# The order of a unit's matmuls: one pass through the depth, alternating between the banks of its two row halves

## The chip, the core and the metric

One NeuronCore of one Trainium2 chip runs the whole program. The metric is device time in microseconds (us) for one execution. Before the change the median of three runs is 1981.53 us (1979.35 to 1982.78).

## What is computed

The reference is one step of a decoder layer for 512 prompt rows and 8 sample rows, 520 rows that share all weights. Cut to what matters here:

```
h = x @ w_in + b_in                       # (520 x 2048) @ (2048 x 9752): pool, q, kv, gates
a = (y_pool * silu(z_pool)) @ w_up_pool   # (520 x 1024) @ (1024 x 2048)
b = (o_nsa  * silu(z_nsa))  @ w_up_nsa    # (520 x 1024) @ (1024 x 2048)
out = layer_norm(ALPHA * x + (sig(g_A) * a + sig(g_B) * b) @ w_out)
```

Between these stand causal pooling, compression of cached keys and values, and attention. The large products are float32 and are made of three products each: an operand is split into a high and a low part in the float32r format, and high x high, low x high and high x low are added up.

## The kernel before

The engines are programmed by hand, each with its own instruction list, and meet through semaphores; nothing but those lists and the semaphores sets the order. Transposed activations lie in `xh` and `xl` (high and low part, 128 partitions x 16 depth steps x 520 rows), in `yh`, `yl`, `yh2`, `yl2` for the two up-projections (8 depth steps).

A **unit** is one tile of 128 output columns for all 520 rows. Its weights, up to 16 depth steps of 128 x 128, are loaded to `wst`, split by ScalarE into `wh` (`split_hi`, L547) and by VectorE into `wl` (`split_lo`, L552), in two buffers `b`. TensorE computes the tile into two PSUM banks, one for each half of 260 rows: banks 0 and 1 for b = 0, banks 2 and 3 for b = 1. `unit` (L554) issues three matmuls of 128 x 128 weights and 260 columns at each depth step `k` and half: L564 (`wh`, high rows), L565 (`wh`, low rows), L566 (`wl`, high rows). It lists all depth steps of the first half and after them all of the second half. It waits once, at its head, for the split weights (`w_lo`, L557) and for both banks to be free (`evac`, L558), and signals once, on its last matmul (`w_used`, L568). The readers of the banks wait for that one signal: `out_tile` (L1008), `silu_tile`, `merge`, `out_h`.

Many units are issued in equal parts, four or eight, with work of other stages between them: page transposes (L643), key transposes (L859), value products (L928). A part is a slice of the unit's list. The stages in order: 16 units of merge gates beside the compression of the cache; 21 units of q, k, v and gates (L675 to L678); attention of the prompt, where `half_unit` (L570, not `unit`) makes the other 16 merge-gate tiles, each half by itself into bank 2 or 3; 8 units of pooling input, 8 of its gate, 8 of the attention's gate; 32 short units of 8 depth steps for the up-projections (L961 to L964); 16 units of the output projection (L976 to L983).

Of the kernel before, what the change touches and what calls it, by code (L numbers as in the profile page):

```python
# [35 lines left out]
HALF = ROWS // 2  # L36
# [28 lines left out]
def build(nc, x_prompt, x_sample, cache_cmp_k, cache_cmp_v, cache_slc_k, cache_slc_v, cache_win_k,  # L65
# [5 lines left out]
    with ExitStack() as ctx:  # L71
# [3 lines left out]
        def sb(name, shape, dt=F32):  # L75
            return ctx.enter_context(nc.sbuf_tensor(name, shape, dt))
# [31 lines left out]
        wh = sb("wh", [P, 2, KD, P], F32R)  # L108
        wl = sb("wl", [P, 2, KD, P], F32R)
# [430 lines left out]
        halves = (slice(0, HALF), slice(HALF, ROWS))  # L540
# [13 lines left out]
        def unit(pe, b, n, passes, banks, part=0, parts=1):  # L554

            if part == 0:
                pe.wait_ge(w_lo[b], n + 1)  # L557
                pe.wait_ge(evac[b], n + 1)  # L558
            work = [(bank, rows, at) for bank, rows in zip(banks, halves) for at in range(len(passes))]
            each = len(work) // parts  # L560
            for bank, rows, at in work[part * each:(part + 1) * each]:
                k, hi, lo = passes[at]
                end = at == len(passes) - 1
                pe.matmul(bank[:, 0:HALF], wh[:, b, k, :], hi[:, rows], start=(at == 0), stop=False)  # L564
                pe.matmul(bank[:, 0:HALF], wh[:, b, k, :], lo[:, rows], start=False, stop=False)  # L565
                last = pe.matmul(bank[:, 0:HALF], wl[:, b, k, :], hi[:, rows], start=False, stop=end)  # L566
            if part == parts - 1:
                last.then_inc(w_used[b], 1)  # L568

# [23 lines left out]
        def _(pe):  # L593
# [44 lines left out]
            def compress_sequence(kv, r, par, new_w1=False):  # L638
                n = r * 2 + (kv * NB + par)
                fill = r + kv * 4  # L640
                for slot in range(4):
                    turn_pages(n, slot)
                    unit(pe, par, fill, x_passes, banks_of[par], 2 * slot, 8)  # L643
                    if slot < 3:
                        unit(pe, par, fill, x_passes, banks_of[par], 2 * slot + 1, 8)
                if new_w1:
                    bias_of_pe(kv)
                for half in range(2):
                    pe.wait_ge(t_evac[half], n * 4 + 5)
                for j in range(CB):  # L650
                    last = pe.matmul(pb[6][:, 0:P], w1[:, j, :], xt[:, par, j, :],  # L651
                                     start=(j == 0), stop=(j == CB - 1))
                last.then_inc(acc_ready, 1)
                unit(pe, par, fill, x_passes, banks_of[par], 7, 8)
                pe.wait_ge(s1_ready, n + 1)
                pe.wait_ge(c2_evac, n + 1)
                if new_w1:
                    pe.wait_ge(step, 4 + 2 * kv)
                if kv == 0:
                    last = pe.matmul(pb[7][:, 0:P], w2[:, 0, :], s1, start=True, stop=True)  # L660
                else:
                    for h in range(NKV):
                        last = pe.matmul(pb[7][0:NBLK, h * HD:(h + 1) * HD], s1[:, h * NBLK:(h + 1) * NBLK],
                                         w2[:, 1, :], start=True, stop=True)
                last.then_inc(c2_ready, 1)
# [1065 lines left out]
```

## Time and profile before

| | before |
|---|---|
| median of three runs | 1981.53 us |
| profiled execution | 1976.47 us |
| span of the profiled execution, first to last instruction | 1975.0 us |
| PE busy | 1868.6 us, 95% |
| mean granted TensorE clock | 0.952 of full speed |
| matmuls of `unit` (L564 to L566) | 8928 of 15028 |

The columns of a row in the lists of instructions are the start in us, the length in us, the engine, the line, the operation, output and inputs, and shapes. Matmuls overlap on their way through the engine, so the length of a row is not what it costs; the distance from one start to the next is. PEld is the loading of weights, which runs beside the matmuls.

### The profile page before, as it was taken

The numbers are of one execution on the slowest core, as the hardware profiler recorded it, in microseconds if no ns is written. First come the engines' busy times: TensorE is split into PE (matmuls) and PEld (weight loads), VectorE is DVE, ScalarE is ACT, GpSimd is POOL, SyncE is SP. The second block draws the span as 40 slices with busy tenths as digits, with TensorE's granted clock in tenths as the row PEclk, the third lists the DMA queues.
The fourth block names the chain that finished last, engine by engine and source line by source line (L and its number), as shares of the span: only waits on it lengthen the run. The fifth ranks groups of instructions, "written<-read, shape, count | busy, mean of one in ns | idle before, by whom it ended". The sixth has DMA issues, their size and how long they took to land.

```text
span 1975.0 us, 38171 instructions
## 1 busy us (share of the span) xinstructions
PE 1868.6 (95%) x15028; PEld 1832.5 (93%) x15028; DVE 677.1 (34%) x1041; ACT 521.2 (26%) x814; POOL 72.7 (4%) x123
## 2 busy tenths in 40 slices
PE   5999999999999989999999999999999999989991
PEld 5999999999999989989988999999989999989991
DVE  3133222331122044444432222254434444423336
ACT  3233223332222133333321222111122333322210
POOL 0000000000000010000000000000000000000002
PEclk8899979999999979999997999879999999999996
DMA  8355635444543262222234554256544345573312
GB/s 250 102 156 149 176 103 155 138 144 137 160 137 89 82 168 64 80 69 66 80 118 120 152 144 128 67 160 181 170 119 123 104 137 144 145 236 85 85 42 86
DMA packets 326690, 249.27 MB, mean 126 GB/s; under 512 B 12629, under 2 KB 313115, under 8 KB 325050
## 3 DMA queue, kind: packets, MB, share of 16 engines
q1 hardware_dynamic: 317994, 213.67, 38.5%
q0 software_dynamic: 8624, 34.61, 5.4%
q8 instruction: 49, 0.80, 0.2%
q14 instruction: 23, 0.19, 0.0%
HBM read 230.03 MB, written 27.03 MB: 130 GB/s over the span
## 4 chain that ended last, share of the span: by engine, by line
PE 47%; issue 12%; DVE 2%; DVEq 1%; ACT 1%; POOLq 0%; DMA 0%; POOL 0%; ACTq 0%; PEldq 0%; PEld 0%
PE bank L564 9%; PE bank L565 9%; PE bank L566 9%; PE bank L914 4%; PE bank L581 3%; PE bank L580 3%; PE bank L582 3%; PE bank L766 2%; PE bank L750 1%; DVE xn L1701 1%; PE bank L736 1%; PE bank L738 1%; PE bank L952 1%; DVEq L1700 0%; PE bank L728 0%
## 5 line engine op out<-in xcount | busy, mean ns | idle before, releaser
L564 PE MATMUL bank<-xh,wh 128*128 128x260 f32 x2464 | 715.6, 290 | 7.4 <-DVE xl L1650 5.0
L565 PE MATMUL bank<-xl,wh 128*128 128x260 f32 x2464 | 701.0, 284 | 0.0
L566 PE MATMUL bank<-xh,wl 128*128 128x260 f32 x2464 | 699.7, 284 | 0.0
L564 PEld LDWEIGHTS bank<-xh,wh 128*128 128x128 f32 x2464 | 469.8, 191 | 8.5 <-DVE xl L1650 5.2
L565 PEld LDWEIGHTS bank<-xl,wh 128*128 128x128 f32 x2464 | 469.3, 190 | 0.0
L566 PEld LDWEIGHTS bank<-xh,wl 128*128 128x128 f32 x2464 | 469.1, 190 | 0.0
L552 DVE TENSOR_TENSOR wl<-wst,wh 128x2048 fp32r<-128x2048 f32 (+1 forms) x125 | 252.2, 2018 | 469.2 <-ACT wh L547 446.9
L547 ACT ACTIVATE wh<-wst 128x2048 fp32r<-128x2048 f32 (+1 forms) x125 | 212.2, 1697 | 142.2 <-PE bank L566 85.6
L580 PE MATMUL bank<-xh,wh 128*128 128x260 f32 x512 | 155.2, 303 | 0.0
L581 PE MATMUL bank<-xl,wh 128*128 128x260 f32 x512 | 145.3, 284 | 0.0
L582 PE MATMUL bank<-xh,wl 128*128 128x260 f32 x512 | 145.0, 283 | 0.0
L565 PE MATMUL bank<-yl,wh 128*128 128x260 f32 x512 | 144.4, 282 | 0.0
L566 PE MATMUL bank<-yh,wl 128*128 128x260 f32 x512 | 144.3, 282 | 0.0
L564 PE MATMUL bank<-yh,wh 128*128 128x260 f32 x512 | 144.3, 282 | 0.0
L651 PE MATMUL bank<-xt,w 128*128 128x128 f32 x1024 | 123.3, 283 | 0.0
L651 PEld LDWEIGHTS bank<-xt,w 128*128 128x128 f32 x1024 | 120.8, 199 | 0.2
L580 PEld LDWEIGHTS bank<-xh,wh 128*128 128x128 f32 x512 | 97.3, 190 | 3.1 <-issue 1.9
L581 PEld LDWEIGHTS bank<-xl,wh 128*128 128x128 f32 x512 | 97.2, 190 | 3.1 <-issue 1.9
L538 ACT ACTIVATE xt<-bank 128x512 f32<-128x512 f32 x64 | 70.3, 1099 | 110.3 <-PE bank L625 110.2
L582 PEld LDWEIGHTS bank<-xh,wl 128*128 128x128 f32 x512 | 97.2, 190 | 0.0
L537 DVE COPY xt<-bank 128x512 f32<-128x512 f32 x64 | 68.6, 1072 | 82.8 <-PE bank L625 82.8
L566 PEld LDWEIGHTS bank<-yh,wl 128*128 128x128 f32 x512 | 96.4, 188 | 0.0
(280 smaller groups left out, 1900.8 us busy)
## 6 DMA issues: line engine op xcount, KB each, us to landing
wst<-in_w_in SPq DMA_DIRECT2D x77, 1024.0 KB, 5.7
stage<-in_cache_cmp_k SPq DMA_DIRECT2D x128, 128.0 KB, 2.2
stage<-in_cache_cmp_v SPq DMA_DIRECT2D x128, 128.0 KB, 2.1
stage<-in_cache_slc_k SPq DMA_DIRECT2D x128, 128.0 KB
stage<-in_cache_slc_v SPq DMA_DIRECT2D x128, 128.0 KB
wst<-in_w_out SPq DMA_DIRECT2D x16, 1024.0 KB, 6.0
merge_gates<-sig POOLq DMA_DIRECT2D x32, 260.0 KB, 2.3
sig<-merge_gates POOLq DMA_DIRECT2D x32, 260.0 KB, 2.9
```

The source lines that it names most:

```text
L537: return eng.tensor_copy(dst, src)
L538: return eng.activation(dst, src, ACT.Copy)
L547: act.activation(wh[:, b, 0:k], wst[:, b, 0:k], ACT.Copy).then_inc(w_hi[b], 1)
L552: dve.tensor_tensor(wl[:, b, 0:k], wst[:, b, 0:k], wh[:, b, 0:k].bitcast(F32), ALU.subtract).then_inc(w_lo[b], 1)
L564: pe.matmul(bank[:, 0:HALF], wh[:, b, k, :], hi[:, rows], start=(at == 0), stop=False)
L565: pe.matmul(bank[:, 0:HALF], wh[:, b, k, :], lo[:, rows], start=False, stop=False)
L566: last = pe.matmul(bank[:, 0:HALF], wl[:, b, k, :], hi[:, rows], start=False, stop=end)
L580: pe.matmul(bank, wh[:, b, k, :], xh[:, k, rows], start=(k == 0), stop=False)
L581: pe.matmul(bank, wh[:, b, k, :], xl[:, k, rows], start=False, stop=False)
L582: last = pe.matmul(bank, wl[:, b, k, :], xh[:, k, rows], start=False, stop=(k == KD - 1))
L651: last = pe.matmul(pb[6][:, 0:P], w1[:, j, :], xt[:, par, j, :], start=(j == 0), stop=(j == CB - 1))
L914: last = pe.matmul(pb[4 + h][:, 0:G], stage8[:, slot, g, h * HD:(h + 1) * HD], rhs(h, at + g), start=(at + g == 0), stop=(at + g == n - 1))
```

## The change

Only the loop in `unit` changes. A part is now a slice of depth steps; at each step the three kinds of matmul are issued in turn, and each kind for the first half and right after it for the second half. The number of matmuls, their operands, the waits at the head and the signal on the last matmul stay. Lines behind it move down by two; in the changed kernel the three kinds stand at L564, L566 and L568.

```
             if part == 0:
                 pe.wait_ge(w_lo[b], n + 1)
                 pe.wait_ge(evac[b], n + 1)
-            work = [(bank, rows, at) for bank, rows in zip(banks, halves) for at in range(len(passes))]
-            each = len(work) // parts
-            for bank, rows, at in work[part * each:(part + 1) * each]:
+            each = len(passes) // parts
+            for at in range(part * each, (part + 1) * each):
                 k, hi, lo = passes[at]
                 end = at == len(passes) - 1
-                pe.matmul(bank[:, 0:HALF], wh[:, b, k, :], hi[:, rows], start=(at == 0), stop=False)
-                pe.matmul(bank[:, 0:HALF], wh[:, b, k, :], lo[:, rows], start=False, stop=False)
-                last = pe.matmul(bank[:, 0:HALF], wl[:, b, k, :], hi[:, rows], start=False, stop=end)
+                for bank, rows in zip(banks, halves):
+                    pe.matmul(bank[:, 0:HALF], wh[:, b, k, :], hi[:, rows], start=(at == 0), stop=False)
+                for bank, rows in zip(banks, halves):
+                    pe.matmul(bank[:, 0:HALF], wh[:, b, k, :], lo[:, rows], start=False, stop=False)
+                for bank, rows in zip(banks, halves):
+                    last = pe.matmul(bank[:, 0:HALF], wl[:, b, k, :], hi[:, rows], start=False, stop=end)
             if part == parts - 1:
                 last.then_inc(w_used[b], 1)
```

On TensorE, in the first up-projection unit, the rows around the middle of the unit before the change are these (a row is the line, the operation, the output's bank and its inputs, the shape):

```order
L565 MATMUL bank0<-yl,wh 128x260
L566 MATMUL bank0<-yh,wl 128x260
L564 MATMUL bank1<-yh,wh 128x260
L565 MATMUL bank1<-yl,wh 128x260
L566 MATMUL bank1<-yh,wl 128x260
L564 MATMUL bank1<-yh,wh 128x260
```

and at the same place now:

```order
L568 MATMUL bank0<-yh,wl 128x260
L568 MATMUL bank1<-yh,wl 128x260
L564 MATMUL bank0<-yh,wh 128x260
L564 MATMUL bank1<-yh,wh 128x260
L566 MATMUL bank0<-yl,wh 128x260
L566 MATMUL bank1<-yl,wh 128x260
```

Where the output changed its bank once in the 48 matmuls of this unit, it now changes at every matmul, and equal weights stand in neighbouring matmuls four times (`wh`) and two times (`wl`) in a row instead of two times and once.

On TensorE, in the first unit beside the compression of the cache, the first part before the change begins behind eight transposes of pages (`stage`, into banks 4 and 5):

```order
L625 MATMUL bank5<-ident,stage 128x128 x4
L564 MATMUL bank0<-xh,wh 128x260
L565 MATMUL bank0<-xl,wh 128x260
L566 MATMUL bank0<-xh,wl 128x260
L564 MATMUL bank0<-xh,wh 128x260
L565 MATMUL bank0<-xl,wh 128x260
```

and now:

```order
L627 MATMUL bank5<-ident,stage 128x128 x4
L564 MATMUL bank0<-xh,wh 128x260
L564 MATMUL bank1<-xh,wh 128x260
L566 MATMUL bank0<-xl,wh 128x260
L566 MATMUL bank1<-xl,wh 128x260
L568 MATMUL bank0<-xh,wl 128x260
```

A part of this unit still has twelve matmuls; it holds two depth steps of both halves where it held four depth steps of one half, and the transposes stand in the same places.

## Rows read from the trace of the kernel before

**Rows 1.** The page, busy time of each engine, share of the span, instructions:

```profile
PE 1868.6 (95%) x15028; PEld 1832.5 (93%) x15028; DVE 677.1 (34%) x1041; ACT 521.2 (26%) x814; POOL 72.7 (4%) x123
```

**Rows 2.** The page, costliest groups: busy us, mean ns of one, idle before:

```profile
L564 PE MATMUL bank<-xh,wh 128*128 128x260 f32 x2464 | 715.6, 290 | 7.4 <-DVE xl L1650 5.0
...
L564 PEld LDWEIGHTS bank<-xh,wh 128*128 128x128 f32 x2464 | 469.8, 191 | 8.5 <-DVE xl L1650 5.2
L565 PEld LDWEIGHTS bank<-xl,wh 128*128 128x128 f32 x2464 | 469.3, 190 | 0.0
...
L564 PE MATMUL bank<-yh,wh 128*128 128x260 f32 x512 | 144.3, 282 | 0.0
```

**Rows 3.** Stretches by engine, then granted clock, DMA share, GB/s:

```profile
520.00:680.00 160.00, 160.00 (x1342) 160.00 (x1341) 29.80 (x13) 35.29 (x41) 0.00 (x0) 1.00 0.38 109
1552.00:1735.00 183.00, 183.00 (x1537) 183.00 (x1536) 84.34 (x128) 64.38 (x82) 16.67 (x31) 1.00 0.50 140
```

**Rows 4.** Instructions in order of time, PE, a unit of q, k, v:

```profile
519.68 0.28 PE L564 MATMUL bank<-xh,wh 128*128 128x260 f32 x1
...
525.18 0.29 PE L565 MATMUL bank<-xl,wh 128*128 128x260 f32 x1
525.31 0.28 PE L566 MATMUL bank<-xh,wl 128*128 128x260 f32 x1
525.43 0.28 PE L564 MATMUL bank<-xh,wh 128*128 128x260 f32 x1
...
528.53 0.28 PE L566 MATMUL bank<-xh,wl 128*128 128x260 f32 x1
528.64 0.28 PE L564 MATMUL bank<-xh,wh 128*128 128x260 f32 x1
...
531.03 0.28 PE L566 MATMUL bank<-xh,wl 128*128 128x260 f32 x1
531.14 0.28 PE L564 MATMUL bank<-xh,wh 128*128 128x260 f32 x1
```

**Rows 5.** The same view, last of 14 such units, middle:

```profile
674.38 0.28 PE L566 MATMUL bank<-xh,wl 128*128 128x260 f32 x1
674.50 0.28 PE L564 MATMUL bank<-xh,wh 128*128 128x260 f32 x1
```

**Rows 6.** The same view, up-projection, middle of the first and last of 32:

```profile
1554.72 0.28 PE L566 MATMUL bank<-yh,wl 128*128 128x260 f32 x1
1554.84 0.28 PE L564 MATMUL bank<-yh,wh 128*128 128x260 f32 x1
...
1732.25 0.28 PE L566 MATMUL bank<-yh,wl 128*128 128x260 f32 x1
1732.37 0.28 PE L564 MATMUL bank<-yh,wh 128*128 128x260 f32 x1
```

**Rows 7.** The same view, attention, 23 matmuls of a half unit, one bank:

```profile
984.86 0.28 PE L581 MATMUL bank<-xl,wh 128*128 128x260 f32 x1
...
987.50 0.28 PE L582 MATMUL bank<-xh,wl 128*128 128x260 f32 x1
```

**Rows 8.** The same view, at half clock, nine neighbours of one bank:

```profile
1317.02 0.42 PE L564 MATMUL bank<-xh,wh 128*128 128x260 f32 x1
...
1318.75 0.42 PE L566 MATMUL bank<-xh,wl 128*128 128x260 f32 x1
```

**Rows 9.** The same view, the pooling's 48 matmuls and what follows:

```profile
1461.08 10.79 PE L952 MATMUL bank<-u,stage 128*128 128x260 f32 x48 [2.77 <-DVE u L1611]
1471.51 0.47 PE L564 MATMUL bank<-xh,wh 128*128 128x260 f32 x1
```

**Rows 10.** Who waited for whom, longest on PE: us in total, times, longest:

```profile
PE bank L625 <- DVE xt L537: 15.7, 2, 8.1
...
PE bank L564 <- DVE xl L1650: 5.0, 1, 5.0
```

## The prediction

> **What bounds the kernel now.** I read the busy times first. TensorE is busy for 1868.6 us of the 1975.0 us span, and no other engine for more than 677.1 us [rows 1]. The list of waits agrees: the longest entry of TensorE is 15.7 us over two waits, and the only long wait ahead of a unit is one of 5.0 us for `xl`, at the head of the output projection [rows 10]. So the time is the number of matmuls times the distance from one start to the next, and the change can gain or lose only in that distance.
>
> The distance comes next. The groups give 2464 + 512 matmuls to each of the three kinds, 8928 in all, and the loading of weights is counted as often as the matmuls, for L565 too, whose weights L564 has just used [rows 2]. In the stretch of q, k, v units 1342 matmuls have a part in 160 us, at the full granted clock; some two of them began before it, which leaves about 119.4 ns for one. The up-projections, 1537 in 183 us, give 119.2 to 119.3 ns [rows 3]. One unit by its starts: 519.68 to 531.14 us, 11.46 us for 96 matmuls, 119.4 ns; its first half takes 5.75 us, 119.8 ns each, its second 5.71 us, 119.0 ns [rows 4]. So the changed loop holds 8928 x 119.4 ns = 1066 us, more than half of the span, with no gap in it.
>
> What is in 119.4 ns? At half the clock (1.2 GHz) nine neighbours in one bank start from 1317.02 to 1318.75 us, eight distances of 216.3 ns: 260 columns at one column in a cycle are 216.7 ns. At that clock nothing is added [rows 8]. At the full clock, 2.4 GHz, 260 columns would be 108.3 ns, so 11.1 ns stand beside the columns. Whether the change moves these 11.1 ns is the question.
>
> **The change part by part.**
>
> *What stays.* Matmuls, weight loads, waits at a unit's head and the one signal on its last matmul are the same in number and place. No wait is added. The second bank is first written at the unit's second matmul, where that was at its middle; the wait at the head covers both banks already, and the banks 0 to 3 have no other writer while units run. The first bank is complete almost half a unit later (48 x 119 ns = 5.7 us). That costs nothing, because its readers wait for the unit's last matmul in either order. A part of a split unit has as many matmuls as before, so transposes, key scores and value products keep their places, and with them the releases of page and key buffers and the transfers that follow. Cost of all this: nothing; its cover is that one signal, and there would be a price only if a reader waited for the first half alone.
>
> *The change of bank, added about 8700 times.* A unit of 96 changed bank once inside and once at its edge; it will change at every matmul. The trace has the price of one change. Inside a q, k, v unit the start behind the change follows 0.12 us after the one ahead (525.31, 525.43); over 14 such units, of which the first and the last are shown, the mean is 121.7 ns [rows 4, 5]. In the 32 up-projection units it is 119.1 ns (first and last shown, 0.12 us each) [rows 6]. At the unit's edge, 531.03 to 531.14, the mean over 14 is 117.5 ns [rows 4]. Against 119.4 ns a change of bank therefore costs between -1.9 and +2.3 ns. Neighbours inside one bank scatter more than that, from 114 to 126 ns (the two ends, 0.11 us behind 528.53 and 0.13 us behind 525.18 in the shown unit [rows 4]), in the same pattern in each unit whichever pair of banks it uses; so I read the scatter as one of the operands' places, and the cost of the bank as 0. The bounds are 8928 x -1.9 ns = -17 us and 8928 x 2.3 ns = +21 us.
>
> *The bank no longer written twice running.* If the 11.1 ns were what a matmul pays for adding to the bank that the one ahead of it is still filling, the first matmul in the other bank would start about 11 ns sooner. Its 117.5 to 121.7 ns show no such thing. Two more rows speak against it. Half units that never change bank go at 2.64 us for 22 distances, 120.0 ns [rows 7], no more than 0.6 ns above the units that do. And the pooling's matmuls of 260 columns, in float32, add to one bank four times running and take 1471.51 - 1461.08 = 10.43 us for 48, 217 ns; at two cycles for a column that would be 216.7 ns, so there adding to the same bank is free [rows 9].
>
> *Equal weights more often in a row.* Weights are loaded once for each matmul today although L565 repeats those of L564 [rows 2]; I see no reason for that to change. The distance behind L564, where the weights stay, is 119.3 ns on average in the 14 units, and behind L565, where they change, 119.7 ns (first and last unit [rows 4, 5]). Cost 0.
>
> *Other neighbours for the reads.* While a matmul reads its rows, the next one's weights are loaded. Of six such pairs at a depth step four stay. Low rows of the first half beside `wl` and high rows of the first half beside the next `wh` go, 119.8 ns each on average in those units. In their place come low rows of the first half beside `wh` and high rows beside `wl`, which no row shows. The six kinds lie between 118.7 and 120.0 ns, so I bound the two new ones by these: (6 x 119.4 - 2 x 119.8 + 2 x 118.7) / 6 = 119.0 and, with 120.0, 119.5 ns. That is -0.4 to +0.1 ns on each, -3.3 to +0.6 us over 8928; I take the middle, about -1 us.
>
> *The sum.* -1 us, against a profiled execution of 1976.47 us; that lies 5.06 us under the median of the runs, 1981.53 us, so the forecast for the median is 1980.5 us. A comparison of this kernel can tell about 0.2%, 4 us, from no change; that is 0.45 ns on each of 8928 matmuls.
>
> **The rivals.**
>
> *Slower: a change of bank costs 2.3 ns.* Mechanism and place: each matmul of a unit, at the full clock, where it starts writing to another bank. For it speaks the middle of the q, k, v units, 121.7 ns; against it the two other kinds of change, 119.1 and 117.5 ns, on the other side of the mean. Price 8928 x 2.3 ns = 20.5 us: 2002 us. It decides the sign from 0.45 ns.
>
> *Slower: the clock.* The stretches that change bank once in 24 and once in 48 matmuls both had the full clock throughout [rows 3], so changes alone don't lower it there. The mechanism would be short gaps at each change, after which the clock falls to half; at 216.3 instead of 119.4 ns a fiftieth of the matmuls would cost 179 x 97 ns = 17 us: 1999 us. The Trainium skill speaks for it (TensorE: Matmul & The Clock Gate, "A second HAM failure mode: psum-queue depth-cycling"): a kernel that cycled through PSUM banks in each iteration had its clock swing between the levels. No run here shows that.
>
> *Faster: the 11.1 ns are of the bank after all* and vanish in alternation that lasts. 8928 x 11.1 ns = 99 us: 1882 us. The rows against it are above. The Trainium skill (same page, "Back-to-back issue gap") gives a lone matmul N / 2.4 + 2.5 ns, 110.8 ns here as an estimate, without a term for the bank; by that (119.4 - 110.8) x 8928 = 77 us would be open to some gain. The trace has no matmul of these that comes so close behind another.
>
> *Faster: the change does more than reorder*, that is, neighbours with equal weights load them once. Half of the matmuls would fall to 108.3 ns: 4464 x 11.1 ns = 50 us, 1932 us. Against it stand the weight loads of L565 [rows 2].
>
> *Faster or slower by the reads.* If the new pairs lie outside the kinds seen, for instance at the ends of the single scatter, 114 to 126 ns, a third of the distances would move by -5.4 to +6.6 ns: -16 to +20 us. I hold a gain of 4 to 10 us for the likelier, since the rows of the second half now follow those of the first without a jump, and the second half is the faster one.
>
> **How the numbers follow.** Forecast, within 4 us of the median: 0.66. Bank change dearer: 0.09. Clock: 0.02. Reads: 0.10 faster, 0.05 slower. Bank effect: 0.05. Weights once: 0.03. So faster 0.18, within 0.2% 0.66, slower 0.16. The range 1972 to 1990 takes in the forecast, the bounds of the reads up to 9 us and the lower half of the bank's price; it leaves out the two large gains, the clock and the far ends of the bank and the reads, together under 0.2.
>
> **What would show it.** In the profile after, the same stretch of q, k, v units should hold 1342 matmuls in 160 us, give or take 4, and the 96 matmuls of a unit 11.46 us; the half units, which the change leaves alone, stay at 120.0 ns; as many weight loads as matmuls; the clock at 1.00 in both stretches. A distance of 121 to 122 ns at every matmul would show a price of the bank, alternating long and short distances one of the reads, and 108 to 111 ns that the bank had held the matmuls back. I am wrong if the time leaves 1977.5 to 1985.5 us with the distance moved by over 0.45 ns.

## The result

The changed kernel takes 1984.54 us (median of 14 runs, 1980.88 to 1988.38), the kernel before 1980.63 us in the same comparison (median of 14, 1976.54 to 1984.52). The ratio is 1.0021 with a 95% interval of 1.0011 to 1.0031: slower by about 4 us. The forecast was 1980.5 us, 1 us faster than before, with 1972 to 1990 as its range. The time lies in the range, and on the other side of no change.

The profiled execution of the changed kernel took 1987.03 us, 10.6 us more than that of before. The page, busy time of each engine, its share of the span and the instructions, of the changed kernel:

```profile
PE 1883.6 (95%) x15028; PEld 1847.0 (93%) x15028; DVE 677.1 (34%) x1041; ACT 521.4 (26%) x814; POOL 72.9 (4%) x123
```

Against [rows 1] the instructions are equal in number and the other engines equally busy; TensorE is busy for 15.0 us longer. The costliest groups of the page (busy us, mean ns of one, idle time before) show the same loads of weights as [rows 2], one for each matmul, though equal weights now stand in neighbouring matmuls:

```profile
L564 PE MATMUL bank<-xh,wh 128*128 128x260 f32 x2464 | 516.8, 291 | 7.4 <-DVE xl L1652 5.0
...
L564 PEld LDWEIGHTS bank<-xh,wh 128*128 128x128 f32 x2464 | 384.2, 191 | 8.6 <-DVE xl L1652 5.2
L566 PEld LDWEIGHTS bank<-xl,wh 128*128 128x128 f32 x2464 | 384.6, 191 | 0.0
```

The busy time of such a group is that of its rows' union, so it shrinks where two rows of one group overlap; it is no gain. Nor did a wait appear. The longest entries of TensorE in the list of waits (us in total, times, longest us) are those of [rows 10], two lines further down in the code, the first with 13.3 us for 15.7:

```profile
PE bank L627 <- DVE xt L537: 13.3, 2, 7.5
...
PE bank L564 <- DVE xl L1652: 5.0, 1, 5.0
```

What changed is the distance from start to start. Stretches by engine (length, busy time and count of PE, PEld, DVE, ACT, POOL, then the granted clock, DMA share and GB/s), q, k, v units and up-projections of the changed kernel:

```profile
520.00:680.00 160.00, 160.00 (x1334) 160.00 (x1334) 29.80 (x13) 35.31 (x41) 0.00 (x0) 1.00 0.38 111
...
1560.00:1720.00 160.00, 160.00 (x1334) 160.00 (x1334) 72.91 (x112) 55.62 (x72) 15.11 (x28) 1.00 0.47 135
```

Before, the first stretch held 1342 [rows 3]; the second one, of the kernel before, in the same view:

```profile
1560.00:1720.00 160.00, 160.00 (x1344) 160.00 (x1343) 72.47 (x113) 55.03 (x70) 14.76 (x28) 1.00 0.49 138
```

Eight and ten matmuls fewer in 160 us, at the full granted clock (1.00) in both. In the instructions in order of time, one unit of q, k, v of the changed kernel (start, length, engine, line, operation; the view joins the two halves' matmuls of a line as x2) takes 5.77 us for its first 48 matmuls and as much for its last 48, 120.2 ns each. In [rows 4] the first and the last 48 had 119.8 and 119.0; there they were the two halves of the rows, here they are the first and the last eight depth steps:

```profile
497.58 0.40 PE L564 MATMUL bank<-xh,wh 128*128 128x260 f32 x2
...
503.35 0.40 PE L564 MATMUL bank<-xh,wh 128*128 128x260 f32 x2
...
509.12 0.40 PE L564 MATMUL bank<-xh,wh 128*128 128x260 f32 x2
```

**Where the time went.** This is the mean distance in ns from each matmul of `unit` to the next start on the engine, at the full clock (distances under 140 ns, so without gaps and without the half clock), by stage:

| stage | before | after |
|---|---|---|
| 21 units of q, k, v, gates | 119.45 | 120.13 |
| 32 up-projection units | 119.31 | 120.14 |
| 8 units, gate of the attention | 119.51 | 120.03 |
| 16 units in parts beside the compression | 120.12 | 119.91 |
| 8 units of pooling input, 8 of its gate | 119.60, 119.87 | 119.37, 119.95 |
| 16 units of the output projection | 119.84 | 119.90 |
| all | 119.65 | 119.97 |

0.32 ns on some 8620 such distances are 2.7 us. They come from the three stages at the head of the table, whose units run one behind the other without work of other stages (the uninterrupted units, below), 0.5 to 0.8 ns each; the others gain or lose 0.2 ns at the most. The 2.7 us lie inside the 2 to 6 us of the interval. They are a count from one profile of each kernel; the timed runs are too coarse to confirm them, as the last experiments show.

The rest of the 10.6 us between the two profiled executions goes with the clock. At half the clock (1.2 GHz) stood 193 us of the one and 216 us of the other; 23 us more at 216.3 ns for 120 ns would cost up to 10 us, an estimate for an engine that is busy throughout. One place, in the attention, in the view of stretches, the kernel before and then the changed one:

```profile
1038.00:1044.00 6.00, 4.79 (x25) 4.40 (x26) 0.98 (x4) 0.00 (x0) 0.00 (x0) 0.67 0.00 0
1044.00:1050.00 6.00, 5.30 (x24) 4.84 (x25) 1.25 (x3) 0.60 (x1) 0.68 (x2) 0.50 0.24 68
1050.00:1056.00 6.00, 5.10 (x46) 5.01 (x44) 3.42 (x3) 2.99 (x3) 2.38 (x2) 0.97 0.61 168
```

```profile
1038.00:1044.00 6.00, 3.78 (x32) 3.57 (x30) 4.30 (x7) 0.00 (x0) 1.26 (x1) 1.00 0.24 72
1044.00:1050.00 6.00, 5.83 (x28) 5.16 (x28) 0.09 (x1) 0.00 (x0) 0.00 (x0) 0.53 0.00 0
...
1068.00:1074.00 6.00, 6.00 (x29) 6.00 (x30) 0.00 (x0) 0.30 (x2) 0.00 (x0) 0.50 0.92 250
```

In both TensorE stands idle for 1 to 2 us and the granted clock falls to half; before, it was back after some 10 us (and fell for another 10 us at 1057 us), afterwards only after 34. This moves from run to run too: over the 14 runs of the changed kernel the mean granted clock was 0.945 at 1988.38 us and 0.949 at 1980.88 us. Two single profiles cannot tell whether the change has a part in it; the timed runs that close the experiments bear on that and leave it open.

### The profile page after: what moved, and what is told of

Read it like the earlier page. It is cut to its first block, busy times and chain, and to the rows that moved or that the text cites. A ratio compares the mean times of both kernels' runs of the same rounds, so it can differ in the third digit from the quotient of the medians.

```text
span 1985.5 us, 38171 instructions
## 1 busy us (share of the span) xinstructions
PE 1883.6 (95%) x15028; PEld 1847.0 (93%) x15028; DVE 677.1 (34%) x1041; ACT 521.4 (26%) x814; POOL 72.9 (4%) x123
## 4 chain that ended last, share of the span: by engine, by line
PE 47%; issue 12%; DVE 2%; DVEq 1%; ACT 1%; POOLq 0%; DMA 0%; POOL 0%; ACTq 0%; PEldq 0%; PEld 0%
PE bank L564 9%; PE bank L568 9%; PE bank L566 9%; PE bank L916 4%; PE bank L583 3%; PE bank L582 3%; PE bank L584 3%; PE bank L768 2%; PE bank L752 1%; DVE xn L1703 1%; PE bank L738 1%; PE bank L740 1%; PE bank L954 1%; DVEq L1702 0%; PE bank L730 0%
## 5 line engine op out<-in xcount | busy, mean ns | idle before, releaser
L564 PE MATMUL bank<-xh,wh 128*128 128x260 f32 x2464 | 516.8, 291 | 7.4 <-DVE xl L1652 5.0
L568 PE MATMUL bank<-xh,wl 128*128 128x260 f32 x2464 | 500.4, 285 | 0.0
L566 PE MATMUL bank<-xl,wh 128*128 128x260 f32 x2464 | 499.7, 285 | 0.0
L564 PEld LDWEIGHTS bank<-xh,wh 128*128 128x128 f32 x2464 | 384.2, 191 | 8.6 <-DVE xl L1652 5.2
L566 PEld LDWEIGHTS bank<-xl,wh 128*128 128x128 f32 x2464 | 384.6, 191 | 0.0
L568 PEld LDWEIGHTS bank<-xh,wl 128*128 128x128 f32 x2464 | 383.9, 191 | 0.0
L582 PE MATMUL bank<-xh,wh 128*128 128x260 f32 x512 | 155.5, 304 | 0.0
L583 PE MATMUL bank<-xl,wh 128*128 128x260 f32 x512 | 145.7, 285 | 0.0
L584 PE MATMUL bank<-xh,wl 128*128 128x260 f32 x512 | 145.4, 284 | 0.0
L568 PE MATMUL bank<-yh,wl 128*128 128x260 f32 x512 | 103.2, 283 | 0.0
L566 PE MATMUL bank<-yl,wh 128*128 128x260 f32 x512 | 103.0, 283 | 0.0
L564 PE MATMUL bank<-yh,wh 128*128 128x260 f32 x512 | 103.0, 282 | 0.0
L582 PEld LDWEIGHTS bank<-xh,wh 128*128 128x128 f32 x512 | 97.6, 191 | 3.1 <-issue 1.9
L583 PEld LDWEIGHTS bank<-xl,wh 128*128 128x128 f32 x512 | 97.4, 190 | 3.1 <-issue 1.9
L584 PEld LDWEIGHTS bank<-xh,wl 128*128 128x128 f32 x512 | 97.6, 191 | 0.0
L627 PE MATMUL bank<-ident,stage 128*128 128x128 f32 x512 | 69.5, 280 | 18.0 <-DVE xt L537 13.3
```

What stands on the lines that cost most here:

```text
L582: pe.matmul(bank, wh[:, b, k, :], xh[:, k, rows], start=(k == 0), stop=False)
L583: pe.matmul(bank, wh[:, b, k, :], xl[:, k, rows], start=False, stop=False)
L584: last = pe.matmul(bank, wl[:, b, k, :], xh[:, k, rows], start=False, stop=(k == KD - 1))
L627: last = pe.transpose(pb[4 + half][:, (h * 2 + g) * P:(h * 2 + g + 1) * P], stage[:, slot, half * 2 + g, h * HD:(h + 1) * HD], ident[:, :])
```

## The experiments

Three things differ between the two orders: how often the bank changes, beside which matmul weights are loaded, and in which turn the rows are read. The theories were that the price lies with the bank, with the pairs of rows and weights, or with the reads of rows alone. Each kernel is read by its distances in the same two places, "q, k, v" and "up" below; the kernel before has 119.45 and 119.31 there, the changed one 120.13 and 120.14. The row shown for each is the stretch from 1560 to 1720 us, all up-projections at the full clock, columns as above; the count falls as the distance rises.

### Bank and reads apart

**e1_banks_only** has the order of before; only the bank alternates.

```
-            work = [(bank, rows, at) for bank, rows in zip(banks, halves) for at in range(len(passes))]
+            work = [(rows, at, j) for rows in halves for at in range(len(passes)) for j in range(3)]
...
+                last = pe.matmul(banks[i % 2][:, 0:HALF], (wh if j < 2 else wl)[:, b, k, :], (lo if j == 1 else hi)[:, rows],
+                                 start=(i < 2), stop=(i >= len(work) - 2))
```

> The order of before (all depth steps of the first half, then of the second, so the reads are those of before), but the output changes its bank at every matmul, as in the changed kernel. The two banks of a unit then hold mixed sums: the products are not those of the reference. Theory 'bank': writing to another bank each time is what lengthened the distance from 119.4 to 120.1 ns, so q, k, v units show 120.1 ns here. Theory 'reads': the distance belongs to the order in which rows and weights are read, so it stays 119.4 to 119.5 ns and the time is that of before, within 0.2%.

**e2_reads_only** has the order of the changed kernel, but writes the first half of the list to one bank and the second to the other, one change of bank in a unit.

```
-                for bank, rows in zip(banks, halves):
-                    pe.matmul(bank[:, 0:HALF], wh[:, b, k, :], hi[:, rows], start=(at == 0), stop=False)
...
+                half = 2 * i // len(work)
+                last = pe.matmul(banks[half][:, 0:HALF], (wh if j < 2 else wl)[:, b, k, :], (lo if j == 1 else hi)[:, rows],
...
```

> The order of reads of the changed kernel (each depth step once, the rows of the two halves in turn), but the first half of a unit's matmuls goes to its first bank and the second half to its second, one change of bank in the unit, as before. The sums in the banks are mixed: the products are not those of the reference. Theory 'bank': 119.4 ns. Theory 'reads': 120.1 ns in the q, k, v units, and the same series of distances, period eight depth steps, as in the changed kernel.

**e3_halves_in_step** stands halfway: at each depth step the three kinds of the first half, then the three of the second, so the bank changes at every third matmul.

```
-            work = [(bank, rows, at) for bank, rows in zip(banks, halves) for at in range(len(passes))]
+            work = [(bank, rows, at) for at in range(len(passes)) for bank, rows in zip(banks, halves)]
```

> One pass through the depth, but at each step the three matmuls of the first half and then the three of the second: the reads stay beside the weights as in before, the bank changes at every third matmul, 32 times in a unit of 96. Theory 'bank': a third of the added 0.69 ns, so 119.7 ns. Theory 'reads': five of six neighbours within a step are those of before, only the step from one half to the other and back is new; between 119.3 and 119.8 ns. A time within 0.2% of before by either.

Measured, e1, e2 and e3 in turn:

```profile
1560.00:1720.00 160.00, 160.00 (x1343) 160.00 (x1342) 72.82 (x112) 55.03 (x70) 15.05 (x28) 1.00 0.49 138
```

```profile
1560.00:1720.00 160.00, 160.00 (x1335) 160.00 (x1334) 72.84 (x112) 54.85 (x70) 15.06 (x28) 1.00 0.49 138
```

```profile
1560.00:1720.00 160.00, 160.00 (x1341) 160.00 (x1340) 72.81 (x112) 55.07 (x70) 15.06 (x28) 1.00 0.49 138
```

With alternating banks alone (e1) the up units stay at 119.32 ns, distance by distance as before; the q, k, v units go to 119.86 ns in a series of their own. With one change of bank and the reads of the changed kernel (e2) the distances are 120.12 and 120.14 ns, and the series of single distances is that of the changed kernel within 0.2 ns. So in the changed order alternation has no part in the 0.7 and 0.8 ns. In the old order it was free in the up units and moved the q, k, v units by 0.4 ns, to a value that neither theory gave. The stretch from 530 to 670 us, inside the q, k, v units, of the kernel before and then of e1:

```profile
530.00:670.00 140.00, 140.00 (x1174) 140.00 (x1174) 27.51 (x12) 32.64 (x38) 0.00 (x0) 1.00 0.39 113
```

```profile
530.00:670.00 140.00, 140.00 (x1171) 140.00 (x1170) 27.51 (x12) 30.94 (x36) 0.00 (x0) 1.00 0.40 116
```

The single distances tell more. The first 24 of such a unit in e1 are, but for the first all within 0.2 ns, those that the kernel before has 24 matmuls later in its unit, at depth steps 8 to 15 of the first half. There the rows begin at the same bytes within 256, in the same turn, as at steps 0 to 7 (the layout is given below), and yet the kernel before takes 119.65 ns on average at steps 0 to 7 and 120.11 at 8 to 15. So the same sequence of reads can go in more than one series of distances. Why alternation sets off another one in these units no run tells. The times of single runs (1976.71 us for e1 and 1981.48 for e2) agree, but they scatter too much to weigh. e3 has 119.60 and 119.58 ns and took 1980.63 us (10 runs) against 1980.95 (13), ratio 0.9987 (0.9972 to 1.0003): no difference that can be told, with the bank changing sixteen times as often as before in a q, k, v unit.

### Which of the operands

**e4_one_step_rows** and **e5_one_step_weights** keep the changed order and hold one operand still, the rows of step 0 and the weights of step 0. In e4:

```
-                k, hi, lo = passes[at]
+                k, hi, lo = passes[at][0], passes[0][1], passes[0][2]
```

and in e5:

```
-                k, hi, lo = passes[at]
+                k, hi, lo = 0, passes[at][1], passes[at][2]
```

> The changed kernel, but every matmul of a unit reads the rows of depth step 0 (the weights go on through the depth): the products are not those of the reference. Theory 'reads', in the form that the place of the rows sets each distance: the series over the depth steps becomes flat, each of the six kinds has one distance at all 16 steps, that of step 0 in the changed kernel (118, 121, 114, 124, 118, about 120 ns). If the weights' place or the output sets it, the series over eight steps (114 to 127 ns) stays.

> The changed kernel, but every matmul of a unit reads the weights of depth step 0 (the rows go on through the depth): the products are not those of the reference. Theory 'place of the rows': the series of the changed kernel stays, 120.1 ns on average, 114 to 127 ns over eight steps. If the weights' place has a part in it, the series changes.

e4 and then e5:

```profile
1560.00:1720.00 160.00, 160.00 (x1374) 160.00 (x1373) 75.36 (x116) 56.60 (x73) 15.59 (x29) 1.00 0.52 144
```

```profile
1560.00:1720.00 160.00, 160.00 (x1334) 160.00 (x1333) 72.92 (x112) 55.57 (x72) 15.10 (x28) 1.00 0.47 134
```

Fixed weights change nothing: 120.14 ns, the same series as the changed kernel. Fixed rows bring 116.7 ns, in a flat series: the same six distances, between 115 and 118 ns, at every depth step. The kernels took 1967.57 us (e4) and 1988.07 us (e5). So the depth step of the weights has no part in the distance in this order. Their place is not tested by it: a step of the weights takes 512 bytes, so all of them begin at the same byte within 256 in every kernel here. What the distance follows is where the rows are read.

One thing in e4 was forecast wrongly. At step 0 of the changed kernel the same six reads in the same turn take 118, 121, 114, 124, 118 and 120 ns to the next start, and e4 was to repeat these; it has 116, 118, 115, 118, 116 and 117. The fourth and fifth of them have three and four equal reads ahead of them and an equal one behind in both kernels, so a distance is not settled by a matmul's own place and those of its neighbours.

By the place of a read I mean the byte at which its first row begins, within a block of 256 bytes of a partition. In the layout of both kernels the rows of step k begin at byte 160 + 32k within 256 bytes of a partition, because a step takes 2080 bytes (520 float32) and 2080 = 8 x 256 + 32; the second half's begin 16 bytes further (1040 = 4 x 256 + 16). The places repeat after eight steps, and so does the series of distances in the changed kernel, which runs between 114 and 127 ns in both kinds of units.

**e6_step_three_rows** is e4 with the rows of step 3, which begin at bytes 0 and 16. **e7_rows_2112** and **e8_rows_2304** read the rows of successive steps 2112 (33 x 64) and 2304 (9 x 256) bytes apart, through slices of the same tensors (528 float32 in e7, 576 in e8; where a tensor ends, the last steps read from its front again):

```
+        def spaced(tensor, n, kd):
+            flat = tensor[:, :, :].rearrange("p k r -> p (k r)")
+            return [flat[:, (k % n) * 576:(k % n) * 576 + ROWS] for k in range(kd)]
```

> As the run that read the rows of depth step 0 throughout (116.7 ns), but with the rows of step 3, whose six distances in the changed kernel are the long ones, 123, 120, 125, 121, 125, 127 ns: the products are not those of the reference. Theory 'place': where the rows begin sets the distance, so the series is flat and long, 120 to 124 ns. Theory 'moving on': it is the going from one step's rows to another's that costs, so the series is flat at 116.7 ns again.

> The changed kernel, but the rows of successive depth steps are read 2112 bytes apart (33 x 64) where they lie 2080 bytes apart, so the products are not those of the reference; the first half's rows then begin at the same place within 64 bytes at each step. Theory 'place within 64 bytes': flat, the value of step 0, 116.7 ns, and some 25 us less in all. Theory 'place within 256 bytes': a series over four steps remains, its mean between 116.7 and 120.1 ns.

> As the run with 2112 bytes, but 2304 bytes apart (9 x 256), so that each depth step's rows begin at the same place within 256 bytes: the products are not those of the reference. Theory 'place' in either form: a flat series at 116.7 ns, as with the rows of step 0 throughout. Theory 'moving on': the series is not flat, or it is flat at 119 ns or more.

e6, e7 and e8 in turn:

```profile
1560.00:1720.00 160.00, 160.00 (x1324) 160.00 (x1323) 71.85 (x112) 55.70 (x72) 14.52 (x27) 1.00 0.48 134
```

```profile
1560.00:1720.00 160.00, 160.00 (x1342) 160.00 (x1341) 72.92 (x113) 54.92 (x70) 15.10 (x28) 1.00 0.49 139
```

```profile
1560.00:1720.00 160.00, 160.00 (x1373) 160.00 (x1373) 73.62 (x114) 57.09 (x72) 15.11 (x28) 1.00 0.52 146
```

Rows of one step throughout are flat again, but at 121.1 ns for step 3 instead of 116.7 for step 0: in this order the place itself has a price. A stride of 2304 bytes, which keeps the place within 256 while the step changes, is as flat and short as one step alone, 116.7 ns. A stride that keeps the place within 64 bytes does not do it (e7: 119.93 and 119.44 ns, in a series over four steps, as the theory of 256 bytes had it). Twenty-four matmuls of an up unit of e8, and then of e6, in order of time, 2.80 us and 2.91 us:

```profile
1599.97 0.40 PE L564 MATMUL bank<-yh,wh 128*128 128x260 f32 x2
...
1602.77 0.40 PE L564 MATMUL bank<-yh,wh 128*128 128x260 f32 x2
```

```profile
1599.96 0.40 PE L564 MATMUL bank<-yh,wh 128*128 128x260 f32 x2
...
1602.87 0.40 PE L564 MATMUL bank<-yh,wh 128*128 128x260 f32 x2
```

e8 took 1963.41 us, 18.4 us below the run of before beside it (1981.80 us), in spite of a mean granted clock of 0.947. e6 took 1990.05 and e7 1981.71 us.

### The same places in the other order

If the place alone set the price, the old order would be as flat with a constant place. **e11_old_order_2304** is e8 in the order of before. **e9_halves_apart_old** and **e10_halves_apart_new** lay the two halves out in blocks of their own, 256 columns at a stride of 1024 bytes (place constant) and 264 at 1056 bytes (place moving by 32), in the old and in the changed order. e11 has on top of e8

```
+            work = [(bank, rows, at) for bank, rows in zip(banks, halves) for at in range(len(passes))]
```

and e9 and e10 take their rows from

```
+        def apart(tensor, n):
+            flat = tensor[:, :, :].rearrange("p k r -> p (k r)")
+            return [(flat[:, k * 256:k * 256 + 256], flat[:, n * 256 + k * 264:n * 256 + k * 264 + 264]) for k in range(n)]
```

> The order of before (one bank for all of a half), with the rows of successive depth steps read 2304 bytes apart, so that each begins at the same place within 256 bytes; the products are not those of the reference. It is the partner of the run of the changed order at 2304 bytes (116.7 ns flat). Theory 'reads alone': with the series of the rows flat in both, the order and the bank cost nothing, 116.7 ns here too (11200 ns for a unit of 96). Theory 'bank': a change of bank at every matmul keeps a price of its own, so this run lies below the other by up to 0.4 ns, 116.3 ns, or, if the bank is better changed, above it.

> The order of before, but the two halves' rows are read from two blocks, 256 columns at 1024 bytes a step and 264 columns at 1056 bytes a step, so that the first half always begins at the same place within 256 bytes and the second at eight places; the products are not those of the reference. Theory 'place': the first half is flat, at 116.7 ns less four columns, about 115 ns, and the second near the 119 to 121 ns of eight places plus four columns, 120 to 122 ns; together 117.5 to 118.5 ns, 9 to 17 us less than before.

> As the run before it, with the changed order, halves in turn; the products are not those of the reference. Theory 'place of a matmul's own rows': the same mean as with the old order within 0.3 ns. Theory 'place of a matmul's rows against those of the one ahead': a flat first half is not to be seen, since each of its matmuls follows one of the second half from eight places; the mean lies 0.3 to 1.5 ns above that of the old order.

e11, e9 and e10 in turn:

```profile
1560.00:1720.00 160.00, 160.00 (x1353) 160.00 (x1352) 72.78 (x112) 55.56 (x71) 15.06 (x28) 1.00 0.49 140
```

```profile
1560.00:1720.00 160.00, 160.00 (x1334) 160.00 (x1333) 70.89 (x109) 54.58 (x71) 14.52 (x27) 1.00 0.47 133
```

```profile
1560.00:1720.00 160.00, 160.00 (x1334) 160.00 (x1334) 72.87 (x112) 55.62 (x72) 15.05 (x28) 1.00 0.47 134
```

The theory missed here. With a constant place the old order has 118.54 and 118.48 ns (e11), between 114 and 121 for single matmuls, not the 116.7 of the changed order. In e9 the first half of an up unit, 24 matmuls of only 256 columns at a constant place, was forecast at 115 ns; after six distances of 117 to 121 ns it goes at an even 120, in all 2.75 us for 23 distances:

```profile
1593.75 0.28 PE L564 MATMUL bank<-yh,wh 128*128 128x256 f32 x1
...
1596.50 0.28 PE L566 MATMUL bank<-yh,wl 128*128 128x256 f32 x1
```

So the distance does not belong to one place by itself; it changes with the sequence in which successive matmuls read. Nor is it settled by the sequence of places. In e11 all reads of a half begin at one place, and still the distances of a q, k, v unit run through 121, 119, 118, 118 and 117 ns (give or take 1) every five matmuls in the first half, and through 119, 121, 119 and 114 every four in the second, while a depth step has three matmuls. Something carries over from one matmul to later ones, and no run tells what. And neither order is the dearer one as such: with the layout of the kernel the changed order costs 0.7 to 0.8 ns more, with 2304 bytes 1.8 to 1.9 ns less. e9 and e10 have 120.28 and 120.14, and 120.14 and 120.14 ns, equal within the 0.3 ns that the theory of a matmul's own place had forecast; since e11 speaks against that theory, they tell no more than that. The single runs took 1977.90 us (e11), 1991.78 (e9) and 1988.07 (e10), beside 1979.58 of before; e11's shorter distances hardly show in its time, at a granted clock of 0.946 against 0.950.

### Moving all rows

This is the test of the theory in complete kernels: all activation rows move, those of x by 16 bytes (**e12_moved16_new** in the changed order, **e13_moved16_old** in that of before) or by 8 (**e14_moved8_new**, changed order). The rows `yh`, `yl`, `yh2` and `yl2` are moved in the same way, and the 4 is a 2 in e14. But the tensors behind the lengthened ones move up as well, so the two pairs of y rows end up 48 and 80 bytes further (40 and 72 in e14); the up units are to be read with that in mind:

```
-        xh = sb("xh", [P, KD, ROWS], F32R)
-        xl = sb("xl", [P, KD, ROWS], F32R)
+        def moved(both, n):
+            return [both[:, 4 + i * n * ROWS:4 + (i + 1) * n * ROWS].rearrange("p (k r) -> p k r", r=ROWS) for i in range(2)]
+        xh, xl = moved(sb("x_hl", [P, 2 * KD * ROWS + 4], F32R), KD)
```

> The changed kernel with all activation rows (x and y, high and low) moved by 16 bytes in SBUF, nothing else. Theory 'place': the places within 256 bytes at which the two halves begin are others than before, so the series of a unit is another and its mean moves from 120.14 ns by at least 0.2 ns, in a direction that the theory doesn't give. Theory 'order as such': the series and the mean stay, 120.1 ns.

> The kernel before with the same move of 16 bytes. Theory 'place': its mean moves as well, and the two orders no longer stand 0.69 ns apart. Theory 'order as such': 119.4 ns, 0.69 ns under the changed order with the same move.

> The changed kernel with the rows moved by 8 bytes. Theory 'place' with a grain of 8 bytes or less: another series and another mean again. With a grain of 16 bytes or more: the series of one of the two neighbours, 120.1 ns or that of the move by 16. Theory 'order as such': 120.1 ns.

e12, e13 and e14 in turn:

```profile
1560.00:1720.00 160.00, 160.00 (x1337) 160.00 (x1336) 73.61 (x112) 55.28 (x72) 15.06 (x28) 1.00 0.48 136
```

```profile
1560.00:1720.00 160.00, 160.00 (x1341) 160.00 (x1340) 73.56 (x112) 55.03 (x70) 15.06 (x28) 1.00 0.48 138
```

```profile
1560.00:1720.00 160.00, 160.00 (x1315) 160.00 (x1314) 70.32 (x107) 52.42 (x68) 14.51 (x27) 1.00 0.46 131
```

| rows of x moved by | old order, q, k, v / up | changed order, q, k, v / up |
|---|---|---|
| 0 | 119.45 / 119.31 | 120.13 / 120.14 |
| 8 bytes | not run | 122.0 / 121.8 |
| 16 bytes | 119.52 / 119.54 | 119.86 / 119.85 |

With the move by 16 bytes the two orders stand 0.3 ns apart instead of 0.7 to 0.8; with the move by 8 bytes each matmul of the changed order is 1.7 to 1.9 ns dearer. On one chip e12 took 1982.97 us (10 runs), before 1983.82 (19), ratio 0.9994 (0.9983 to 1.0004); e13 1978.00 us (10 runs), ratio 0.9982 (0.9968 to 0.9997). e14 took 2002.12 us in its one run. The distances of e13, 119.66 ns over all units, are those of before, 119.65; so its ratio comes from something other than the matmuls of `unit`, and I don't count it as a better kernel. It goes with the clock: the mean granted clock of its ten runs is 0.950, that of the 19 runs of before beside it 0.948.

This limits what the times can say. e12 and e13 differ by the order alone, and their medians stand 5.0 us apart; their distances, 119.76 and 119.66 ns over all units, give 0.8 us of it, and their mean clocks are 0.948 and 0.950. Two kernels with equal distances, before and e13, differ by as much. In the 14 runs of the changed kernel 0.001 of the clock goes with 1.7 us. So the clock could account for 1 or 2 of the 3.9 us of the change, or for none: the runs of before in that comparison have no clock on record. Whether the order has a part in the clock stays open. None of the 14 runs of the changed kernel reached 0.950, and 2 of the 10 of e12; of before it was 3 of 19 on the chip of e12 and 7 of 13 on that of e3, and of e13, which has its order, 8 of 10.

## Why the prediction went to the wrong side

**What bounds the kernel** held. No wait was added, the other engines are as busy as before, and the time moved to the side to which the distances moved. That the change could act on the time by the distance alone is not shown: the distances give 2.7 of the 3.9 us, and e13 moved by more than that without them.

**What stays, at no cost** held. The half units, which the change leaves alone, have 119.60 ns on average after 119.62; fourteen distances of one of them in the changed kernel, in order of time, 1.67 us:

```profile
983.80 0.28 PE L582 MATMUL bank<-xh,wh 128*128 128x260 f32 x1
...
985.47 0.28 PE L584 MATMUL bank<-xh,wl 128*128 128x260 f32 x1
```

**The change of bank** was read rightly as 0: e2 has the dear distances without the alternation, e1 the cheap ones with it in the up units. The bounds of -1.9 to +2.3 ns came from single members of a series that scatters by as much inside one bank. Only the 0.4 ns in the q, k, v units of e1 leave a doubt, in an order that neither kernel has.

**The bank no longer written twice running** and **weights loaded once** fell as rivals: no mean distance fell to 108 ns, and the loads are 15028 as before. The Trainium skill (TensorE: Matmul & The Clock Gate, "Back-to-back issue gap") gives a lone matmul 110.8 ns, an estimate from its formula; in these streams, with a load of weights for each matmul, the shortest mean in any run was 116.7 ns, in e4 and e8, and the measurement decides.

**The clock.** With a change of bank at every matmul the granted clock stayed at 1.00 in both stretches of units. The swing between the levels that the Trainium skill tells of a kernel that cycles through banks (same page, "A second HAM failure mode: psum-queue depth-cycling") was not seen in them. Over the whole program the clock is the open end named above.

**Other neighbours for the reads** is the step that failed, by its premise and its sign: -0.4 to +0.1 ns, taken as -1 us, and +0.32 ns over all units, +2.7 us, measured. It gave each pair of a read and the weights loaded beside it a fixed price, kept four of the six pairs at theirs and bounded only the two new ones. In the q, k, v units it went the other way round. The two new pairs came out at 119.2 (low rows of the first half beside `wh`) and 120.4 ns (high rows of the first half beside `wl`), one inside the bounds and one 0.4 ns above, on average 119.8 like the two that went. The four kept pairs rose by 0.5, 0.7, 1.0 and 2.0 ns, which is all of the 0.7 ns on a matmul. A pair has no fixed price: with the same pairs, e4, e6 and e8 have 116.7, 121.1 and 116.7 ns, by nothing but where the rows lie, and the step of the weights doesn't matter (e5). The distance changes with the sequence in which the rows are read (e2), and each matmul's predecessors in that sequence changed, those of the kept pairs too. The trace before could have warned: the same three kinds gave 119.8 ns in the first half and 119.0 in the second [rows 4], with the same weights, and each member of the series came back in every unit. I read that as a matter of the operands' places and then used means over pairs that leave the place out.

**The reads as a rival** named the right cause, but kept the premise that only the new pairs move; they did not lie outside the kinds seen by more than 0.4 ns. Its slower branch (+6.6 ns on a third of the distances, +20 us, chance 0.05) was five to seven times too dear (3.9 us by the times, 2.7 by the distances), and the reason for which I held a gain likelier, no jump from half to half, is refuted by the sign. What could have been foreseen is that places, not pairs, are the unknown, so that both signs were open by about as much. That the time lies in the range is luck: the range was widened for a price of the bank, which is nothing, and for a gain by the reads.

**What would show it.** 1342 matmuls in 160 us give or take 4 were 1334, and the 11.46 us of a unit were 11.53 us. Half units, weight loads and the clock in both stretches came as said. The sign for a price of the reads, distances that alternate between long and short, came as a series over eight depth steps.

**What stays open.** Why a start place costs what it does, what carries over from matmul to matmul, and why the order decides so differently at different strides, no run tells; nor whether the order has a part in the clock; nor why the output projection reads the same rows at 119.84 ns before the change and the q, k, v units at 119.45. And a complete kernel with rows 2304 bytes apart was not tried: it needs 14,336 bytes more in each partition, and no run shows that they are to be had, so the 1963.41 us of e8 are no offer yet.

## What to carry to other kernels

When matmuls follow each other without a gap, a new order is also a new sequence of read addresses; time both orders with the rows moved by a few bytes before crediting or blaming the order, the bank or the weights. Where memory allows it, try a row stride that keeps the place, and several start places with it: here a stride of 2304 bytes was worth 3.5 ns on each matmul of the q, k, v and up units in the changed order and 0.8 to 0.9 ns in the old one, with starts at bytes 160 and 176, while a constant place at bytes 0 and 16 cost 1.0 ns (e6). Means over kinds of instructions hide such a price; a single unit's series of distances, laid beside the depth step, shows it. A difference of a few us in the time is to be laid beside the granted clock of the same runs first.

## What the hardware showed beyond that

The 11.1 ns that stand beside 260 columns at 2.4 GHz are no constant. With the same instructions they went from 8.3 ns (116.7 in e4 and e8) over 12.8 (121.1 in e6) to 13.7 (122.0 in e14), by nothing but the bytes at which the moving rows begin; 8 bytes were worth 1.9 ns on a matmul of the q, k, v units, on 8928 matmuls 17 us, an estimate. At 1.2 GHz nothing of it was seen: inside the half-clock stretches the matmuls of `unit` stand 216.8 ns apart before, 216.7 in e6, 216.8 in e8 and 216.7 in e14, where 260 columns at one in a cycle are 216.7.
